# Conditioning vectors summed over partitions by transposes and VectorE sums in place of one-column products

## What was changed

Each of the five accumulators is now turned instead of multiplied: 16 transposes of 128 x 128, in two halves of eight, into the PSUM banks T[2] and T[3]. After each half VectorE sums the 1024 columns in groups of 128 (tensor_reduce) into eight columns of adac. After the second half it adds the bias. The ten halves are spread over the chunks: each goes in ahead of step 3 of a chunk (twice there is a second one ahead of step 5). The transposes wait until VectorE has summed the half before, and VectorE, behind the low part of a step three ahead, waits for the transposes. The two early sums stay as products (first_sum).

```diff
+ADA_SUMS = ((1, 0), (2, 0), (3, 0), (2, 1), (4, 0))
+FOLD_UP = {"b": ((3, 1, 0), (5, 1, 1))}
+FOLD_DOWN = {("a", 1): ((3, 0, 0),), ("a", 2): ((3, 0, 1),), ("b", 0): ((3, 2, 0),), ("b", 1): ((3, 2, 1),),
+             ("b", 2): ((3, 3, 0),), ("b", 3): ((3, 3, 1),), ("c", 0): ((3, 4, 0), (5, 4, 1))}
...
-        pool.wait_ge(ada_col, 5)
+        pool.wait_ge(ada_col, 6)
...
-        def ada_finish(q):
-
-            dve.wait_ge(ada_summed, q + 2)
-            part, bufs = ADA_ORDER[q]
-            dve.tensor_tensor(adac[:, part, :], T[:, 3, 0:KT], bada[:, KT * part:KT * part + KT], ALU.add)
-            if len(bufs) == 2:
-                dve.tensor_tensor(adac[:, 6 + part, :], T[:, 3, KT:2 * KT], bada[:, KT * part:KT * part + KT], ALU.add)
-            dve.memset(ones_again[:], 1.0).then_inc(ada_col, 1)
-            dve.wait_ge(ada_col, q + 1)
+        def ada_fold(v, half):
+
+            q, c = ADA_SUMS[v]
+            part = ADA_ORDER[q][0]
+            col = adac[:, part + 6 * c, 8 * half:8 * half + 8]
+            dve.wait_ge(ada_turned, 2 * v + half + 1)
+            dve.tensor_reduce(col, T[:, 2:4, :].rearrange("p a (t n) -> p (a t) n", n=P), AX_X, ALU.add).then_inc(ada_folded, 1)
+            if half:
+                dve.wait_ge(ada_folded, 2 * v + 2)
+                link(dve.tensor_tensor(adac[:, part + 6 * c, :], adac[:, part + 6 * c, :], bada[:, KT * part:KT * part + KT], ALU.add))
+                dve.memset(ones_again[:], 1.0).then_inc(ada_col, 1)
+                dve.wait_ge(ada_col, v + 2)
...
-        def body(s, d=0, post=None, n=8, adas=(), k0=0):
+        def body(s, d=0, post=None, n=8, adas=(), k0=0, fold=()):
 
             adas = list(adas)
             for k in range(k0, n):
                 lo(s + 3 + k, d)
+                for at_, v, half in fold:
+                    if at_ == k:
+                        ada_fold(v, half)
...
-            body(s0, adas=begun + [(run_up, k) for k in range(first)], k0=5 if g == "a" else 0)
-            if fin_up is not None:
-                ada_finish(fin_up)
+            body(s0, adas=begun + [(run_up, k) for k in range(first)], k0=5 if g == "a" else 0, fold=FOLD_UP.get(g, ()))
...
-                         adas=[(run_down, 4 * c + k) for k in range(4)] if run_down is not None else ())
+                         adas=[(run_down, 4 * c + k) for k in range(4)] if run_down is not None else (), fold=FOLD_DOWN.get((g, c), ()))
...
-                if c == 0 and fin_down is not None:
-                    ada_finish(fin_down)
...
+        def steps(s, k0, k1, parity, acts, ready, e=None, d=0, de=0, per=8, width=N, fold=()):
 
             if k0 == 0 and e is not None and not (isinstance(e, int) and e <= 0):
                 pe.wait_ge(bank_evac, e + de)
             for k in range(k0, k1):
+                for at_, v, half in fold:
+                    if at_ == k:
+                        ada_turn(v, half)
...
-        def ada_part(q, c, out):
-
+        def ada_turn(v, half):
+
+            q, c = ADA_SUMS[v]
+            if half == 0:
+                pe.wait_ge(ada_used, ADA_END[q])
+                pe.wait_ge(ada_col, v + 1)
+            else:
+                pe.wait_ge(ada_folded, 2 * v + 1)
+            for t in range(8):
+                mm = pe.transpose(T[:, 2 + t // 4, (t % 4) * P:(t % 4 + 1) * P], accs(q)[c][:, half, t * P:t * P + P], ident)
+            mm.then_inc(ada_turned, 1)
+
+        def first_sum(c):
+
+            pe.wait_ge(ada_used, ADA_END[0])
+            out = G[:, 3, 0:KT] if c else T[:, 3, 0:KT]
             for t in range(KT):
-                mm = pe.matmul(out[:, t:t + 1], accs(q)[c][:, t // 8, (t % 8) * P:(t % 8 + 1) * P],
-                               ones_col[:], start=True, stop=True)
-            if q == 0 or c == len(accs(q)) - 1:
-                mm.then_inc(ada_summed, 1)
-
-        def ada_sum(q):
-
-            pe.wait_ge(ada_used, ADA_END[q])
-            if q >= 1:
-                pe.wait_ge(ada_col, q)
-            for c in range(len(accs(q))):
-                ada_part(q, c, T[:, 3, KT * c:KT * c + KT])
-
-        def first_sum(c):
-
-            pe.wait_ge(ada_used, ADA_END[0])
-            ada_part(0, c, G[:, 3, 0:KT] if c else T[:, 3, 0:KT])
+                mm = pe.matmul(out[:, t:t + 1], accs(0)[c][:, t // 8, (t % 8) * P:(t % 8 + 1) * P], ones_col[:], start=True, stop=True)
+            mm.then_inc(ada_summed, 1)
```

More of the change, by code:

```diff
@@ L253, in build @@
         sem("ada_used"), sem("ada_summed"), sem("ada_col"), sem("ada_zero"), sem("first_read"))
+    ada_turned, ada_folded = sem("ada_turned"), sem("ada_folded")
     squared, mean_ready, root_ready, rstd_ready = sem("squared"), sem("mean_ready"), sem("root_ready"), sem("rstd_ready")
@@ L1493, in _ @@
         tile = 0
-        for g, n, run_up, run_down, fin_up, fin_down in (("a", 8, 4, 5, None, 1), ("b", 8, 7, 8, 2, 3),
-                                                         ("c", 6, 9, None, None, 4)):
+        for g, n, run_up, run_down in (("a", 8, 4, 5), ("b", 8, 7, 8), ("c", 6, 9, None)):
             s0, u0 = 2 * FIRST_LOAD["up1" + g], UP0["up1" + g]
@@ L1772, in step @@
             mm.then_inc(step_done, 1)
-        def steps(s, k0, k1, parity, acts, ready, e=None, d=0, de=0, per=8, width=N):
+        def steps(s, k0, k1, parity, acts, ready, e=None, d=0, de=0, per=8, width=N, fold=()):
             if k0 == 0 and e is not None and not (isinstance(e, int) and e <= 0):
@@ L1837, in last_steps @@
                     mm.then_inc(block_done, 1)
-        def ada_part(q, c, out):
-            for t in range(KT):
-                mm = pe.matmul(out[:, t:t + 1], accs(q)[c][:, t // 8, (t % 8) * P:(t % 8 + 1) * P],
-                               ones_col[:], start=True, stop=True)
-            if q == 0 or c == len(accs(q)) - 1:
-                mm.then_inc(ada_summed, 1)
-        def ada_sum(q):
-            pe.wait_ge(ada_used, ADA_END[q])
-            if q >= 1:
-                pe.wait_ge(ada_col, q)
-            for c in range(len(accs(q))):
-                ada_part(q, c, T[:, 3, KT * c:KT * c + KT])
+        def ada_turn(v, half):
[8 more added lines that the diff above has]
+            mm.then_inc(ada_turned, 1)
         def first_sum(c):
             pe.wait_ge(ada_used, ADA_END[0])
-            ada_part(0, c, G[:, 3, 0:KT] if c else T[:, 3, 0:KT])
+            out = G[:, 3, 0:KT] if c else T[:, 3, 0:KT]
+            for t in range(KT):
+                mm = pe.matmul(out[:, t:t + 1], accs(0)[c][:, t // 8, (t % 8) * P:(t % 8 + 1) * P], ones_col[:], start=True, stop=True)
+            mm.then_inc(ada_summed, 1)
         def keep_busy(n, bank_=2):
@@ L2036, in turn_up @@
             mm.then_inc(turned, 1)
-        for g, n, fin_up, fin_down in (("a", 8, None, 1), ("b", 8, 2, 3), ("c", 6, None, 4)):
+        for g, n in zip("abc", UPS1):
             s0, e0, u0, r = 2 * FIRST_LOAD["up1" + g], FIRST_EVAC["up1" + g], UP0["up1" + g], prepped("up1")
@@ L2044, in ready, with up_pair @@
                 return a_ready, u0 + k + 1
-            def up_pair(s, e, u, d, de, du, tail=False, finish=None, begun=2):
+            def up_pair(s, e, u, d, de, du, tail=False, fold=(), begun=2):
                 for c in range(2):
-                    steps(s + 8 * c, 2 if c else begun, 8, c, H, r, d=d)
+                    steps(s + 8 * c, 2 if c else begun, 8, c, H, r, d=d, fold=() if c else fold)
                     if tail and c == 1:
@@ L2054, in up_pair @@
                     turn_up(u + c, e + 2 * c + 2, d, du, de)
-                    if c == 0 and finish is not None:
-                        ada_sum(finish)
             if g == "a":
@@ L2061, in _ @@
                 begin("up1", x, s0, 0, r)
-                up_pair(s0, e0, u0, 0, 0, 0, finish=fin_up, begun=3)
+                up_pair(s0, e0, u0, 0, 0, 0, fold=FOLD_UP.get(g, ()), begun=3)
             else:
                 steps(s0, 0, 2, 0, H, r, e0 - 2)
-                up_pair(s0, e0, u0, 0, 0, 0, finish=fin_up)
+                up_pair(s0, e0, u0, 0, 0, 0, fold=FOLD_UP.get(g, ()))
             with pe.Fori(0, n // 2 - 2) as i:
@@ L2069, in _ @@
             for c in range(4):
-                steps(sd + per * c, 2 if c == 0 else 0, 4 if n == 6 and c == 3 else per, c % 2, A, ready, ed + 2 * (c - 1), per=per)
+                steps(sd + per * c, 2 if c == 0 else 0, 4 if n == 6 and c == 3 else per, c % 2, A, ready, ed + 2 * (c - 1), per=per,
+                      fold=FOLD_DOWN.get((g, c), ()))
                 if n == 6 and c == 3:
                     last_steps(sd + 22, A[0], 8, ready)
-                if c == 0 and fin_down is not None:
-                    ada_sum(fin_down)
                 if c == 1 and g == "c":
-                    pe.wait_ge(ada_col, 5)
+                    pe.wait_ge(ada_col, 6)
                     pe.transpose(T[0:KT, 3, 0:P], adac[:, 2, :], ident).then_inc(g_turned, 1)
```

## The program it belongs to

```python
def ada_modulation(cond, w, b):          # cond: 2048, w: 2048 x 12288
    m = jax.nn.silu(cond) @ w + b
    return jnp.split(m[..., None, :], N_MOD, axis=-1)

# in the second block, with l = 0
sh_a, sc_a, g_a, sh_m, sc_m, g_m = ada_modulation(c, w_ada[l], b_ada[l])
csh_a, csc_a, cg_a, csh_m, csc_m, cg_m = ada_modulation(c_ctx, w_ada[l], b_ada[l])
h = modulate(rms_norm(x, norm_attn_w[l]), sh_a, sc_a)
hc = modulate(rms_norm(ctx, norm_attn_w[l]), csh_a, csc_a)
```

## Where the time went without the edit

| what | value |
|---|---|
| time, median of 3 runs | 2204.59 us (2201.56 to 2212.33) |
| profiled execution | 2216.0 us, span 2214.3 us |
| PE busy | 2178.5 us, 98% of the span |
| DVE busy | 1509.7 us, 68% |
| ACT busy | 1077.6 us, 49% |
| PE's share of the chain that ended last | 94% |
| mean granted TensorE clock | 0.988 |

### Its profile

The page is one execution under the profiler, slowest core; times in us unless marked ns, Lnnn a source line. Parts: engine busy times, 40 slices in busy tenths (PEclk is TensorE's granted clock), DMA queues, the critical chain, the costliest instruction groups (busy, mean ns, idle before and its releaser), DMA issues.

```text
span 2214.3 us, 32621 instructions
## 1 busy us (share of the span) xinstructions
PE 2178.5 (98%) x10384; PEld 1806.5 (82%) x10384; DVE 1509.7 (68%) x1884; ACT 1077.6 (49%) x1449; POOL 133.0 (6%) x233
## 2 busy tenths in 40 slices
PE   8999999999999999999999999999999999999998
PEld 7888888888788888888887778888888888888876
DVE  7997689788995888768676263556545655555656
ACT  6445554655433554345468355455434434434433
POOL 2110001010100000100000000001000000000000
PEclk9999899999999999999999999999999999999999
DMA  9887077888896888977754350557766766766652
GB/s 333 290 265 243 2 266 229 262 274 272 265 302 215 280 264 275 322 234 244 231 177 148 112 181 22 169 172 257 223 195 228 221 198 209 238 193 210 222 175 102
DMA packets 277670, 482.72 MB, mean 218 GB/s; under 512 B 25997, under 2 KB 118485, under 8 KB 276257
## 3 DMA queue, kind: packets, MB, share of 16 engines
q1 hardware_dynamic: 247168, 367.22, 51.1%
q0 software_dynamic: 30192, 113.72, 16.8%
q10 hardware_dynamic: 176, 0.08, 0.0%
HBM read 478.81 MB, written 2.11 MB: 217 GB/s over the span
## 4 chain that ended last, share of the span: by engine, by line
PE 94%; ACT 2%; DVE 2%; issue 1%; DMA 1%; POOL 0%; ACTq 0%; POOLq 0%; DVEq 0%
PE G L1769 28%; PE G L1771 28%; PE G L1770 28%; PE T L2035 1%; PE T L2153 1%; PE T L1956 1%; PE T L1842 1%; PE G L1936 1%; PE T L1800 1%; PE G L2133 1%; ACT w_hi L578 1%; PE T L1981 0%; ACT junk L524 0%; PE T L1983 0%; PE T L1982 0%
## 5 line engine op out<-in xcount | busy, mean ns | idle before, releaser
L1052 DVE TENSOR_TENSOR w_lo<-raw,w_hi 128x1024 fp32r<-128x1024 f32 x696 | 839.7, 1217 | 456.8 <-ACT w_hi L578 454.3
L578 ACT ACTIVATE w_hi<-raw 128x1024 fp32r<-128x1024 f32 x696 | 732.0, 1055 | 843.4 <-PE G L1771 840.1
L1769 PE MATMUL G<-w_hi,h_hi 128*128 128x512 f32 (+1 forms) x1904 | 746.8, 392 | 5.2 <-ACT p L601 2.3
L1771 PE MATMUL G<-w_hi,h_lo 128*128 128x512 f32 (+1 forms) x1904 | 739.8, 389 | 0.0
L1770 PE MATMUL G<-w_lo,h_hi 128*128 128x512 f32 (+1 forms) x1904 | 739.3, 388 | 0.0
L1769 PEld LDWEIGHTS G<-w_hi,h_hi 128*128 128x128 f32 x1904 | 358.5, 188 | 78.8 <-issue 4.8
L1771 PEld LDWEIGHTS G<-w_hi,h_lo 128*128 128x128 f32 x1904 | 358.1, 188 | 74.1
L1770 PEld LDWEIGHTS G<-w_lo,h_hi 128*128 128x128 f32 x1904 | 358.5, 188 | 71.0
L1769 PE MATMUL G<-w_hi,a_hi 128*128 128x512 f32 x880 | 346.5, 394 | 3.3 <-issue 2.6
L1771 PE MATMUL G<-w_hi,a_lo 128*128 128x512 f32 x880 | 344.4, 391 | 0.0
L1770 PE MATMUL G<-w_lo,a_hi 128*128 128x512 f32 x880 | 344.3, 391 | 0.0
(11 more groups left out here) (273 smaller groups left out, 1262.3 us busy)
## 6 DMA issues: line engine op xcount, KB each, us to landing
ada_w<-in_w_ada POOLq DMA_DIRECT2D x192, 512.0 KB, 4.8
raw<-in_w_up SPq DMA_DIRECT2D x352, 256.0 KB, 4.4
raw<-in_w_mlp_up SPq DMA_DIRECT2D x256, 256.0 KB, 2.9
raw<-in_w_mlp_down SPq DMA_DIRECT2D x256, 256.0 KB, 3.3
raw<-in_w_in SPq DMA_DIRECT2D x208, 256.0 KB, 3.9
raw<-in_w_down SPq DMA_DIRECT2D x176, 256.0 KB, 4.6
raw<-in_w_out SPq DMA_DIRECT2D x128, 256.0 KB, 3.7
raw<-in_w_in SPq DMA_DIRECT2D x16, 136.0 KB, 3.5
```

The costliest lines, as they stand in the source:

```text
L578: act.activation(w_hi[:, s % 4, :, 0:width], raw[:, s % 8, :, 0:width], ACT.Copy).then_inc(hi_ready, 1)
L1052: dve.tensor_tensor(w_lo[:, s % 4, :, 0:width], raw[:, s % 8, :, 0:width], w_hi[:, s % 4, :, 0:width].bitcast(F32), ALU.subtract).then_inc ...
L1769: pe.matmul(out, ah, wh, start=f, stop=False)
L1771: mm = pe.matmul(out, al, wh, start=False, stop=l)
```

## Forecast, written ahead of the run

TensorE was taken to bound the kernel: 21.5 us of products plus 6.3 us of half-clock tails removed, less 8.8 us of transposes and 3 us of sums, gives 16.0 us saved, so 2189 us, range 2181 to 2200.

## Timing with the edit

About level: a run takes 0.41% less time than it did.

The changed kernel takes 2199.09 us (median of 20 runs, 2195.04 to 2205.42) against 2208.27 us before (median of 20 runs, 2201.56 to 2216.76). The ratio is 0.9959, with a 95% interval of 0.9951 to 0.9968, so it is 9.2 us faster, 0.4%. The profiled execution took 2204.2 us.

A forecast was written before the change was run, and what follows sets the result against it.

The forecast's parts named there:

- TensorE sets the end, so all that its queue or its clock loses comes off the time.: Whole kernel: TensorE, busy 98% of the span and 94% of the chain; removed products 21.5 us, half-clock tails 6.3 us.
- VectorE has 4 us or more to spare per 22 us in most chunks.: Most chunks: VectorE has room for added sums and waits; not in down1a, where it is busy 21.5 and 21.3 of 22 us.
- The falls of the clock go with the products.: Behind three of four product groups: half-clock tails of 1.9, 1.7 and 2.7 us, 6.3 us in all, expected to go.
- 80 transposes take 8.8 us.: Added on TensorE: eight transposes take 0.88 us in the trace before, so 80 add 8.8 us.
- Ten sums cost 3 us, in down1a.: Added on VectorE: ten sums of about 1.2 us; two fall in down1a, where VectorE is full, charged 3 us.
- The rival: At all ten handshakes TensorE pays sum and wait, 2.2 us each, 22 us not 3, about 2208 us; no separate chance.

## Review

### Why the forecast of 2189 us was too low

The kernel became faster by 9.2 us (2208.3 to 2199.1 us), where 16.0 us were forecast. The main cause of the gain is that long blocks of one-column products went from TensorE's queue at two places, up1b and down1c, with the half clock that they brought: up1b up to its chunk 2 went from 56.5 to 46.7 us, down1c from chunk 1 to 2 from 26.2 to 20.6 us. The main cause of the shortfall is that at the two other places, down1a and down1b, the products had stood where TensorE would have waited for VectorE anyway: down1a grew from 94.8 to 97.0 us and the stretch with down1b from 229.2 to 232.7 us. Some 4 us of the 10 us between 2189 and 2199.1 us are no part of this: they lie in the time of the kernel before, 2204.6 us by the three executions known to the forecast and 2208.3 us by twenty.

- **"TensorE sets the end, so all that its queue or its clock loses comes off the time."** This is the step that failed. It was true for the whole and not for each place. With 15 of 16 products left out and nothing put in their place, the kernel took 2196.1 us, 13.3 us less, where the products with their falls were put at 27.8 us. In down1a that run took 95.1 us, as long as with the products (94.8 and 95.5 us in two traces), with TensorE busy for 3.1 us less and idle for 3.4 us more. VectorE, busy for 21.5 of 22 us, sets the pace there, 3.53 us a step against 2.72 us on TensorE, so the idle time took the products' place. The forecast had used VectorE's load for the added sums, but not for the removed products.
- **"VectorE has 4 us or more to spare per 22 us in most chunks."** This was taken to hold for down1b too, and it failed there. VectorE is busy for 16 to 18 of 22 us, but of its 20.5 us of waits in down1b before the change 16.9 us are for conditioning tiles, with low parts queued behind them. In the kernel before a wait of 5.03 us ended at 877.70 us, while TensorE worked through its products from 873.65 to 877.13 us and wasn't held up. Without the block VectorE's wait of 3.88 us gave TensorE 2.55 us of idle time and 3.4 us at half clock. The run with the products left out, which has neither transposes nor sums, has the same: a wait of 3.58 us, a gap of 2.71 us and 3.4 us at half clock. With the tiles of down1b cut to an eighth in their transfer, the stretch with down1b went from 232.7 to 228.0 us in the changed kernel, and stayed (229.2 and 229.8 us) in the kernel before. So with tiles in time the change saves 1.8 us there by one trace of each, as forecast. The times, 2195.5 and 2207.5 us, are 12 us apart instead of 9.2, which is the same way but not clear of the noise.
- **"The falls of the clock go with the products."** Right. Between 500 and 1150 us 20.5 us at half clock, in two traces of the kernel before, became 3.4 us, and those stand behind the wait in down1b. The same products, in eights at the new places, left no half clock there and took 2204.1 us. So the length of the block counts, and not only the kind of instruction. The clock fell although TensorE was busy for 5.00 of 5.00 us (686 to 691 us). The Trainium skill, TensorE: Matmul & The Clock Gate, What's actually happening, says that the gate follows how busy the array has been recently; the trace agrees only if "busy" is not read as the share of busy time in the profile. The Trainium skill, TensorE: Matmul & The Clock Gate, Part 4: PE-mode transpose, says that transposes don't count as busy in the same way. The traces don't bear this out: ahead of the second block 84 transposes in a row took 9.33 us, at a granted clock of 1.00 in all eight traces, where 3.6 to 4.4 us of products had a fall within or behind them in eight of nine cases.
- **"80 transposes take 8.8 us."** Nearly right: at the eight places where nothing waits behind them, eight took 0.79 to 0.85 us from start to start, some 8 us in all.
- **"Ten sums cost 3 us, in down1a."** They cost less. Against the run with the products left out (95.1 us) down1a took 1.9 us more (97.0 us) for 16 transposes of about 0.1 us and two sums together. With each sum replaced by a copy of eight columns it took 96.0 us, one trace of each. By the whole time the medians are 2.0 us apart (2197.1 and 2199.1 us), and the intervals overlap.
- **The rival: each of the ten handshakes between TensorE and VectorE is paid in full, 22 us in all.** It did not happen. TensorE stood idle ahead of its transposes at one of the ten places, for 0.27 us, and right behind them at two, for 0.84 us in down1a and 0.35 us in down1b.

Place by place, forecast against trace (before to after, us). A forecast is the products and their tail of half clock removed, the transposes added, and for down1a the sums:

| place | forecast | traced |
|---|---|---|
| down1a | -3.6 + 1.8 + 3.0 = +1.2 | 94.8 to 97.0, +2.2 |
| up1b chunks 0 to 2 | -10.1 - 1.9 + 1.8 = -10.2 | 56.5 to 46.7, -9.8 |
| up1b chunk 2 to up1c (with down1b) | -3.6 - 1.7 + 3.5 = -1.8 | 229.2 to 232.7, +3.5 |
| down1c | -4.2 - 2.7 + 1.8 = -5.1 | 26.2 to 20.6, -5.6 |
| sum | -15.9 | -9.7 |

Down1b alone misses by 5.3 us. The two traces differ by 11.8 us in all; 2.2 us of that are in up1a, whose code is the same and which took 190.1 to 192.4 us in eight traces. What stays open is why the tile is late, by its own size or by the weights that are moved beside it.

### What to carry to other kernels

Price a removal at each place by what comes next there: take the block out on paper and ask which wait the bottleneck engine meets, in the rows of the engine that feeds it. "98% busy" can hide several microseconds of work that cover another engine's wait. Read a feeding engine's slack by what its idle time waits for: idle time in front of a late transfer, with the next weights queued behind it, is no reserve. Many small products in one block can cost clock on top of their own time, here 20.5 us at half clock in all; spread in eights they cost none in this stretch.

### What the runs showed of the hardware

- A block of one-column float32 products lowers TensorE's clock to half while the profile shows it 100% busy: 64 records took 10.1 us, 8.6 us and 11.2 us in three traces, each with a fall, and after 32 records a fall came in eight of nine cases. In eights, the same instructions kept the clock at 1.00.
- A block of 84 float32 transposes of 128 x 128, 9.33 us long, kept the clock at 1.00 in all eight traces.
- A float32 transpose of 128 x 128 (one record, 0.10 to 0.11 us from start to start) is half as dear as a float32 product of 128 x 128 by one column (two records, 0.22 us), although it moves 128 columns. The Trainium skill, TensorE: Matmul & The Clock Gate, Terms, names a transpose mode that is four times faster for FP32. The trace agrees in direction and not in size: sixteen float32 matmuls of 256 columns took 6.96 us from start to start (1374.85 to 1381.81 us in the kernel before), 0.22 us for 128 columns, twice the time of a transpose.
- The stretch with the two early sums, the same code in all kernels, took 92.5 to 98.3 us in eight executions. One profile can be several microseconds off the median for reasons that lie outside the change.
